# Two-layer mLSTM / differential-attention backbone with a mixture of experts: the first layer's experts taken in turn of few and many blocks, and the second layer's PSUM sums zeroed by ScalarE

**Profile.** How to read it: one execution, slowest core, us unless ns; L and a number is a source line. 1 busy time by engine, 2 the same in 40 slices (tenths; PEclk the granted TensorE clock), 3 DMA queues, 4 the chain that set the end, 5 groups by cost and what they waited for, 6 DMA issues and landing times. The chain is left out here.

```text
span 1747.0 us, 35299 instructions
## 1 busy us (share of the span) xinstructions
PE 1339.1 (77%) x14204; PEld 860.8 (49%) x14205; DVE 663.1 (38%) x1736; ACT 402.8 (23%) x752; POOL 80.7 (5%) x94
## 2 busy tenths in 40 slices
PE   4899997796876776899986398886778696666665
PEld 2577886584443333455544276654544353333333
DVE  1777616764211111122111888168533232211222
ACT  2311113423221111222222413244212121111111
POOL 1000000000000000000002004200000000000000
PEclk7899999999888788999998699998879999999999
DMA  9576217055499999999982644460459999999997
GB/s 359 199 281 225 96 49 289 1 196 241 192 416 418 421 422 420 419 415 414 419 346 61 253 156 163 164 241 16 180 208 423 425 421 421 422 423 421 422 424 292
DMA packets 112568, 514.13 MB, mean 294 GB/s; under 512 B 13845, under 2 KB 15246, under 8 KB 96126
## 3 DMA queue, kind: packets, MB, share of 16 engines
q1 hardware_dynamic: 104066, 502.77, 71.7%
q0 software_dynamic: 8240, 10.50, 1.9%
q10 hardware_dynamic: 204, 0.07, 0.0%
HBM read 497.65 MB, written 15.60 MB: 294 GB/s over the span
## 5 line engine op out<-in xcount | busy, mean ns | idle before, releaser
L1242 PE MATMUL bank<-arena 128*32 128x256 f32 x3008 | 196.2, 414 | 77.7 <-DMA arena<-in_e_w_gu_dram 64.6
L1418 PE MATMUL bank<-arena 128*32 128x256 f32 x2176 | 151.5, 430 | 124.7 <-DMA arena<-in_e_w_gu_dram 118.3
L249 PE MATMUL bank<-place_r 128*128 128x512 f32 x512 | 206.5, 403 | 15.6 <-DVE place_r L244 11.3
L250 PE MATMUL bank<-place_r 128*128 128x512 f32 x512 | 201.6, 394 | 0.0
L251 PE MATMUL bank<-place_r 128*128 128x512 f32 x512 | 201.5, 394 | 0.0
L1242 PEld LDWEIGHTS bank<-arena 128*32 128x32 f32 x3008 | 103.5, 117 | 164.2 <-DMA arena<-in_e_w_gu_dram 80.6
L1418 PEld LDWEIGHTS bank<-arena 128*32 128x32 f32 x2176 | 72.4, 121 | 199.1 <-DMA arena<-in_e_w_gu_dram 135.6
L1296 DVE TENSOR_TENSOR arena<-arena,bank 128x128 f32<-128x128 f32 x47 | 13.5, 288 | 328.9 <-ACT arena L1315 328.9
L249 PEld LDWEIGHTS bank<-place_r 128*128 128x128 f32 x512 | 97.6, 191 | 45.3 <-issue 11.4
L1490 DVE TENSOR_TENSOR arena<-arena,bank 128x128 f32<-128x128 f32 x34 | 9.8, 287 | 260.5 <-ACT arena L1519 260.5
L251 PEld LDWEIGHTS bank<-place_r 128*128 128x128 f32 x512 | 97.3, 190 | 21.3
(11 more groups left out here) (295 smaller groups left out, 1650.1 us busy)
## 6 DMA issues: line engine op xcount, KB each, us to landing
arena<-in_e_w_gu_dram SPq DMA_DIRECT2D x128, 2048.0 KB, 30.6
arena<-in_e_w_dn_dram SPq DMA_DIRECT2D x64, 2048.0 KB, 34.0
arena<-in_ada_w_dram SPq DMA_DIRECT2D x24, 2048.0 KB, 7.9
arena<-in_m_w_in_dram SPq DMA_DIRECT2D x8, 2048.0 KB, 8.3
arena<-in_d_w_in_dram SPq DMA_DIRECT2D x6, 2048.0 KB, 8.1
ys<-S SPq DMA_DIRECT2D x1, 8192.0 KB, 33.7
ys<-arena POOLq DMA_DIRECT2D x47, 128.0 KB, 7.3
arena<-in_m_w_out_dram SPq DMA_DIRECT2D x2, 2048.0 KB, 11.6
```

The lines of the kernel that those rows point to most:

```text
L249: pe.matmul(to, lh, rl, start=start, stop=False)
L250: pe.matmul(to, ll, rh, start=False, stop=False)
L1242: last = pe.matmul(bank[1][32 * q:32 * q + 32, 0:256], lhs, w[:, :, q * P:(q + 1) * P], start=(k == 0), stop=(k == KT - 1), skip_group_che ...
L1418: last = pe.matmul(bank[1][32 * q:32 * q + 32, 0:256], lhs, w[:, :, q * P:(q + 1) * P], start=(k == 0), stop=(k == KT - 1), skip_group_che ...
```

**Old kernel.**

- median of 3 runs: 1751.71 us (1749.74 to 1752.14)
- profiled execution: 1748.67 us, span 1747.0 us
- mean granted TensorE clock: 0.918
- busy: PE / DVE / ACT: 1339.1 us (77%) / 663.1 us (38%) / 402.8 us (23%)
- DMA, layer 0's expert phase: 412 to 425 GB/s from 480 to 900 us
- layer 0's experts, first gate-up matmul to last down matmul: 445.7 to 942.7 us
- layer 1's experts, first gather to last down matmul: 1281.2 to 1736.8 us

**Task.**

```python
def hier_moe(xt, grp_w, grp_b, exp_w, exp_b, w_gu, w_dn):
    n_tok = xt.shape[0]
    gprob = jax.nn.softmax((xt @ grp_w).astype(F32) + grp_b.astype(F32), axis=-1)
    gp_top, g_idx = lax.top_k(gprob, 1)
    elog = ((xt @ exp_w).astype(F32) + exp_b.astype(F32)).reshape(n_tok, N_GROUPS, EXPERTS_PER_GROUP)
    elog_g = elog[jnp.arange(n_tok), g_idx[:, 0]]
    e_val, e_idx = lax.top_k(elog_g, TOP_K)
    gate = (gp_top * jax.nn.softmax(e_val, axis=-1)).reshape(-1)
    eid = (g_idx * EXPERTS_PER_GROUP + e_idx).reshape(-1)
...
    def expert_block(args):
        t_blk, e = args
        xb = xt[t_blk]
        g_, u_ = jnp.split(xb @ w_gu[e], 2, axis=-1)
        return (jax.nn.silu(g_) * u_) @ w_dn[e]
...
    y = y.reshape(cap, -1) * gate_buf[:, None].astype(y.dtype)
    return jax.ops.segment_sum(y, tok_buf, num_segments=n_tok)
```

**Change tried.** In layer 0, `route` also sorts the experts. Each expert gets a key, its number of blocks times 32 less its own number, with a large constant added for experts 0, 1 and 2, so that these stay in front. The rank of an expert is the number of keys above its own. The table `RANKS` says which rank stands at each place: 0, 1, 2, then 17, 3, 18, 4, 19, 5, ... 30, 16, and 31 at the last place. So after the first three an expert of few blocks and one of many take turns, the one with the most blocks at place 4, and the one of the last rank at place 31. `tab` holds counts and first blocks by place, and 32 more entries, which expert stands at each place; SyncE reads those to load the weights. The tokens' slots in `ys` follow the new order. Layer 1 keeps the order of expert numbers.

In layer 1, the four PSUM banks of the sum are zeroed by four ScalarE activations (a copy with scale 0), and TensorE waits for them before its first block.

The diff, cut to its core (the names of new semaphores and comments' lines are left out):

```diff
@@ -53,6 +53,9 @@
 NBMAX = TOK // B
 TMAX = NE + 2 * TOK // B
 YROWS = TMAX * B
+
+FIXED = 3
+PLACES, RANKS, WHO, NCONST = NE + NBMAX, 2 * NE + NBMAX, 3 * NE + NBMAX, 3 * NE + NBMAX + 1
 
 
 
@@ -184,9 +187,9 @@
     sc = sb("sc", [P, KT, 32])
     small = sb("small", [P, 896])
     eps = sb("eps", [P, 1])
-    iot = sb("iot", [P, 96], I32)
-    iof = sb("iof", [P, 96])
-    tab = sb("tab", [1, 2 * NE + 1], I32)
+    iot = sb("iot", [P, NCONST + 1], I32)
+    iof = sb("iof", [P, NCONST + 1])
+    tab = sb("tab", [1, 3 * NE + 1], I32)
     pos = sb("pos", [P, 2, TILES], I32)
     gat = sb("gat", [P, 2, TILES])
     slot_key = sb("slot_key", [P, 2, TILES])
@@ -390,6 +393,13 @@
                 pool.memset(MASK[:, 2, 2 * P:3 * P], NEG).then_inc(const, 1)
                 pool.iota(iot[:, 0:NE], pattern=[[-1, NE]], base=NE, channel_multiplier=0).then_inc(const, 1)
                 pool.iota(iot[:, NE:NE + NBMAX], pattern=[[B, NBMAX]], base=B, channel_multiplier=0).then_inc(const, 1)
+                pool.iota(iot[:, PLACES:PLACES + NE], pattern=[[1, NE]], base=0, channel_multiplier=0).then_inc(const, 1)
+                pool.iota(iot[:, RANKS:RANKS + FIXED], pattern=[[1, FIXED]], base=0, channel_multiplier=0).then_inc(const, 1)
+                half = (NE - FIXED) // 2
+                pool.iota(iot[:, RANKS + FIXED:RANKS + NE - 1].rearrange("p (a b) -> p a b", b=2), pattern=[[1, half], [-half, 2]],
+                          base=FIXED + half, channel_multiplier=0).then_inc(const, 1)
+                pool.iota(iot[:, RANKS + NE - 1:RANKS + NE], pattern=[[1, 1]], base=NE - 1, channel_multiplier=0).then_inc(const, 1)
+                pool.iota(iot[:, WHO:WHO + 1], pattern=[[1, 1]], base=0, channel_multiplier=1).then_inc(const, 1)
                 for at, src in rows[6:]:
                     pool.dma_start(rowv[0:1, at:at + src.shape[1]], src).then_inc(rowp, 16)
                 pool.wait_ge(scr, 3)
@@ -401,8 +411,8 @@
                 dve.memset(eps[:], EPS).then_inc(scr, 1)
                 dve.memset(sc[:], 0.0).then_inc(scr, 1)
                 dve.memset(rw[:], 0.0).then_inc(scr, 1)
-                dve.wait_ge(const, 12)
-                dve.tensor_copy(iof[:, 0:NE + NBMAX], iot[:, 0:NE + NBMAX]).then_inc(scr, 1)
+                dve.wait_ge(const, 17)
+                dve.tensor_copy(iof[:, 0:NCONST], iot[:, 0:NCONST]).then_inc(scr, 1)
                 dve.wait_ge(scr, 4)
                 dve.wait_ge(vt_t, 3)
                 dve.tensor_copy(vT[:, 0, 0:96], bank[0][:, 0:96]).then_inc(vt_r, 1)
@@ -1008,12 +1018,17 @@
         m1, m2, mg, gs, e2, r, t1, t2 = (take(nt) for _ in range(8))
         tot = take(nt, NE)
         ncol, nb, base = take(1), take(1), take(NE)
+        rank_key, rank, place_of, fixed_first = (take(1) for _ in range(4))
+        at_place, behind, ahead = take(NE), take(NE), take(NE)
+        in_order = layer == 0
         key32 = iof[:, 0:NE]
         lgt, lgc = sem(f"route{layer}_logit_rows"), sem(f"route{layer}_logit_rows_copied")
         lgm, dv, ac, cn, pm, nbd, tbm, tbd, rt, re, chain = (sem(f"route{layer}_{n}") for n in (
             "logits", "vector", "scalar", "counts", "prefix", "blocks", "table_mm", "table",
             "row_turned", "row_ready", "chain"))
         gate_mm, gate_copied = sem(f"route{layer}_gate_mm"), sem(f"route{layer}_gate")
+        keys_ready, keys_row, placed, places_row, shares_ready, base_row = (sem(f"route{layer}_{n}") for n in (
+            "keys", "keys_row", "placed", "places_row", "earlier", "base_row"))
         rows = [S1[:, 0, :], S1[:, 1, :], G[:, 0, :], G[:, 1, :]]
         with nc.Block() as block:
             @block.sync
@@ -1055,9 +1070,22 @@
                     last = pe.matmul(bank[2][0:NE, 0:P], cnt[:, j, :], ones[:], start=(j == 0), stop=(j == nt - 1))
                 last.then_inc(pm, 1)
                 pe.wait_ge(nbd, 2)
-                pe.matmul(bank[3][:, 0:NE], bc(nb[0:NE, :], [NE, P]), ident[0:NE, 0:NE], start=True, stop=True)
-                pe.matmul(bank[3][:, NE:2 * NE], bc(nb[0:NE, :], [NE, P]), before[0:NE, 0:NE], start=True, stop=True)
-                pe.matmul(bank[3][:, 2 * NE:2 * NE + 1], bc(nb[0:NE, :], [NE, P]), ones[0:NE, 0:1], start=True, stop=True).then_inc(tbm, 1)
+                if in_order:
+                    pe.wait_ge(keys_ready, 1)
+                    pe.matmul(bank[0][0:NE, 0:NE], bc(rank_key[0:NE, :], [NE, NE]), ident[0:NE, 0:NE], start=True, stop=True).then_inc(keys_row, 1)
+                    pe.matmul(bank[3][:, 2 * NE:2 * NE + 1], bc(nb[0:NE, :], [NE, P]), ones[0:NE, 0:1], start=True, stop=True)
+                    pe.wait_ge(placed, 2)
+                    pe.matmul(bank[2][0:NE, 0:NE], bc(place_of[0:NE, :], [NE, NE]), ident[0:NE, 0:NE], start=True, stop=True).then_inc(places_row, 1)
+                    pe.matmul(bank[3][:, 0:NE], bc(nb[0:NE, :], [NE, P]), at_place[0:NE, :], start=True, stop=True)
+                    pe.matmul(bank[3][:, 2 * NE + 1:3 * NE + 1], bc(iof[0:NE, WHO:WHO + 1], [NE, P]), at_place[0:NE, :], start=True, stop=True)
+                    pe.wait_ge(placed, 3)
+                    pe.matmul(bank[3][:, NE:2 * NE], bc(nb[0:NE, :], [NE, P]), behind[0:NE, :], start=True, stop=True).then_inc(tbm, 1)
+                    pe.wait_ge(shares_ready, 1)
+                    pe.matmul(bank[0][:, 0:NE], bc(nb[0:NE, :], [NE, P]), ahead[0:NE, :], start=True, stop=True).then_inc(base_row, 1)
+                else:
+                    pe.matmul(bank[3][:, 0:NE], bc(nb[0:NE, :], [NE, P]), ident[0:NE, 0:NE], start=True, stop=True)
+                    pe.matmul(bank[3][:, NE:2 * NE], bc(nb[0:NE, :], [NE, P]), before[0:NE, 0:NE], start=True, stop=True)
+                    pe.matmul(bank[3][:, 2 * NE:2 * NE + 1], bc(nb[0:NE, :], [NE, P]), ones[0:NE, 0:1], start=True, stop=True).then_inc(tbm, 1)
 
             @block.scalar
             def _(act):
@@ -1080,6 +1108,8 @@
                 ch = Chain(chain)
                 L = lambda ins: ch.link(dve, ins)
                 w3 = lambda v, n: bc(v.unsqueeze(2), [P, nt, n])
+                if in_order:
+                    L(dve.tensor_scalar(fixed_first[0:NE, :], iof[0:NE, WHO:WHO + 1], float(FIXED), float(NE * NE), ALU.is_lt, ALU.mult))
                 dve.wait_ge(lgt, 1)
                 dve.tensor_copy(S2[:, 0, 0:nt * P], bank[3][:, 0:nt * P]).then_inc(lgc, 1)
                 dve.wait_ge(lgm, 1)
@@ -1128,15 +1158,39 @@
                 dve.wait_ge(nbd, 1)
                 dve.tensor_scalar(tmp[0:NE, 0, 0:NBMAX - 1], iof[0:NE, NE:NE + NBMAX - 1], ncol[0:NE, :], 1.0,
                                   ALU.is_lt, ALU.add, accum_out=nb[0:NE, :]).then_inc(nbd, 1)
+                if in_order:
+                    dve.wait_ge(nbd, 2)
+                    L(dve.tensor_scalar(rank_key[0:NE, :], nb[0:NE, :], float(NE), iof[0:NE, WHO:WHO + 1], ALU.mult, ALU.subtract))
+                    dve.scalar_tensor_tensor(out=rank_key[0:NE, :], in0=fixed_first[0:NE, :], scalar=1.0, in1=rank_key[0:NE, :],
+                                             op0=ALU.mult, op1=ALU.add).then_inc(keys_ready, 1)
                 L(dve.tensor_copy(rk.rearrange("p t n -> p (t n)"), bank[1][:, 0:nt * NE]))
+                if in_order:
+                    dve.wait_ge(keys_row, 1)
+                    L(dve.tensor_scalar(tmp[0:NE, 0, 0:NE], bank[0][0:NE, 0:NE], rank_key[0:NE, :], 0.0, ALU.is_gt, ALU.add,
+                                        accum_out=rank[0:NE, :]))
+                    dve.tensor_scalar(at_place[0:NE, :], iof[0:NE, RANKS:RANKS + NE], rank[0:NE, :], None, ALU.is_equal).then_inc(placed, 1)
+                    dve.wait_ge(placed, 1)
+                    dve.tensor_tensor_reduce(tmp[0:NE, 1, 0:NE], at_place[0:NE, :], iof[0:NE, PLACES:PLACES + NE], 1.0, 0.0,
+                                             ALU.mult, ALU.add, place_of[0:NE, :]).then_inc(placed, 1)
+                    dve.wait_ge(placed, 2)
+                    dve.tensor_scalar(behind[0:NE, :], iof[0:NE, PLACES:PLACES + NE], place_of[0:NE, :], None, ALU.is_gt).then_inc(placed, 1)
                 L(dve.tensor_copy(tot.rearrange("p t n -> p (t n)"), bank[1][:, 128:128 + nt * NE]))
                 for j in range(1, nt):
                     L(dve.tensor_tensor(rk[:, j, :], rk[:, j, :], tot[:, j - 1, :], ALU.add))
                     if j + 1 < nt:
                         L(dve.tensor_tensor(tot[:, j, :], tot[:, j, :], tot[:, j - 1, :], ALU.add))
+                ntab = 2 * NE + 1
+                first_blocks = bank[3][:, NE:2 * NE]
+                if in_order:
+                    ntab = 3 * NE + 1
+                    first_blocks = bank[0][:, 0:NE]
+                    dve.wait_ge(places_row, 1)
+                    dve.tensor_scalar(ahead[0:NE, :], bank[2][0:NE, 0:NE], place_of[0:NE, :], None, ALU.is_gt).then_inc(shares_ready, 1)
                 dve.wait_ge(tbm, 1)
-                dve.tensor_copy(tab[0:1, :], bank[3][0:1, 0:2 * NE + 1]).then_inc(tbd, 1)
```

(29 more changed lines are left out.)

**Estimate beforehand.** Layer 0's expert phase was taken as bound by weight loads to about 910 us, then by the engine's leftover blocks to 942.7. 1751.7 - 25 - 3.5 = 1723 us, stated as 1725 for possible load gaps, range 1717 to 1736.

**Outcome.** Faster: a run takes 1.8% less time than it did.

| | before | after |
|---|---|---|
| median | 1750.72 us (4 runs, 1748.17 to 1752.14) | 1721.76 us (4 runs, 1715.84 to 1722.49) |
| ratio | | 0.9822 (95% interval 0.9801 to 0.9843) |
| profiled execution | 1748.67 us, span 1747.0 us | 1722.49 us, span 1720.9 us |

The account below looks back on a forecast made before the run.

Parts of the forecast that it names:

- gaps between loads: Layer 0's expert phase: some early load gaps possible behind the two three-block experts; forecast put at 1725 instead of 1723 us.
- the second leg of the forecast: Layer 0: a one-block and two-block pair costs the engine about 24 us, against two loads of 15.5 us each.
- The terms of layer 0: Layer 0's expert phase: -32.8 + 5 + 2 + 1 = -25 us.
- a tail of 32.8 us becomes 5: End of layer 0's loads: about four blocks left shrink to one, whose down product takes 3 to 6 us.
- the sort costs 2: Layer 0, before the first weight request: seven vector operations and two more hand-overs to TensorE delay it about 2 us.
- the stores that now fall before the loads' end: Layer 0: about four more result stores fall before the loads' end, costing 1 us.
- The term of layer 1: Start of layer 1's experts: 7.2 us of zeroing matmuls leave the path, 3.5 us given back, net -3.5 us.
- the clock's give-back: Layer 1's first gate-up product: without the zeroing, all of it and more runs at 1.2 GHz, giving back 3.5 us.
- The way to a slower kernel: Layer 0's expert phase: clock stays near 0.75, blocks take 10.8 us, phase ends 13 us later; 1761 us; slower chance 0.04.

**Why the prediction was right in its direction and size, with two terms mis-sized.**

The forecast was 1725 us (1717 to 1736), from -25 us in layer 0, -3.5 us in layer 1 and 2 us allowed for gaps between loads. Measured: 1721.76 us against 1750.72, ratio 0.9822 (0.9801 to 0.9843).

**The main cause: work left behind the last weight load in layer 0.** In the old order the weight loads ended at 909.5 us and TensorE still worked off about four blocks until 942.7 us, 33.2 us; the experts with two and three blocks stood late (TensorE was busy 11.8 to 15.5 us of each 20 us from 500 to 700 us, and 17.7 to 19.5 us from 720 to 900 us). In the new order the last expert has one block, and 4.4 us after the last weights everything is done. From the first weight request to the last down product the phase took 483.6 us before and 458.7 us after, 24.9 us less. With the new order but layer 1's banks still zeroed by matmuls, the kernel took 1728.0 us against 1751.8 for the kernel before. With the whole sort kept and the zeroing on ScalarE, but the experts taken by number again, the phase was back at 483.2 us and the kernel took 1748.7 us, which is the gain of layer 1 less the sort. With the turns run backwards, so that the three-block experts stood near the end, the loads took as long as in the kernel after (453.0 and 454.3 us) but left 16.0 us of work, and the kernel took 1731.5 us.

**That the loads stay saturated** was the second leg of the forecast, and it needs the turn of few and many. With the most blocks first and the same one-block experts at the end, the rate was 320 to 407 GB/s in the ten windows of 20 us from 520 to 720 us while TensorE was busy 17.7 to 18.9 us of each, the loads took 470.6 us instead of 454.3, and the kernel took 1736.1 us beside 1752.7 for the kernel before: slots came free more slowly than weights could come in. In the new order an expert with two or three blocks has a one-block expert before it and behind it, and no window from 480 to 900 us lies under 412 GB/s; the gaps that the forecast allowed for did not come. The Trainium skill, "DMA: Bandwidth & Descriptors", section "Where 436 GB/s comes from", puts the ceiling of the 16 ports at 435 GB/s, and says that for transfers between HBM (where the weights lie) and SBUF (the core's own memory) a limit of about 358 GB/s binds. The windows here, 412 to 423 GB/s at a busy share of 1.0, lie just under the first and well above the second, and the measurement decides.

**The terms of layer 0.** Forecast: a tail of 32.8 us becomes 5, the sort costs 2, the stores that now fall before the loads' end (about four) cost 1; -25 us in sum. Measured: 33.2 becomes 4.4 (-28.8), the first request comes 2.8 us later after the copy of the token counts (30.3 instead of 27.5 us; 1.7 us of it pass before the table is ready), and the loads took 454.3 us instead of 450.4 (+3.9). Together -22.2 us, 3 us short of the forecast. The last term was the mis-sized one. Eight stores of 131 kB came after the loads' end before the change and two after it, so six and not four now fall before it, 1.9 us at 415 GB/s. Over 440 us from the first request the DMA engines moved 415 GB/s instead of 417, which makes the other 2 us; why they did is open.

**The term of layer 1 was too small: 3.5 us forecast, 5.8 us measured.** The step that failed was the clock's give-back. The forecast took the zeroing matmuls as work that brings the granted clock up, so that without them the first block would run longer at the lower level (1.2 GHz). It did not: the first gate-up product took 5.53 us before and 5.65 us after, and the level rose 14.1 us after the first gather before the change (1281.2 to 1295.3 us) and 8.5 us after it (1260.8 to 1269.3 us). The 7.1 us of zeroing matmuls, which contract a single row, had run wholly at the lower level and left it low. When they contracted 128 rows, in one run, they took 5.32 us instead of 7.19 and the first gate-up product behind them 3.66 us. The Trainium skill, "TensorE: Matmul & The Clock Gate", section "What's actually happening", says of the clock that "the default state is throttled, and activity releases the throttle". The 128-row passes agree with that; the one-row passes, in which TensorE was busy without a gap for 7.1 us at the lower level, don't show it. What really kept the gain under 7.1 us was hidden time that came to light: TensorE now waits 0.50 us for ScalarE's copy of the gathered rows, and the gap ahead of the first gate-up product is 1.27 us instead of 0.60. With the 0.12 us that this product took longer, that is the 1.3 us between 7.1 and 5.8. What fills the longer gap is open: VectorE's copy, the last thing named before it, had ended 0.8 us earlier. That the gain of this part reaches the end of the kernel came as forecast: behind the second gate-up product both kernels take 444.7 us.

**The way to a slower kernel did not come.** The forecast's strongest way there was a granted clock near 0.75 through the whole of layer 0's expert phase, because the waits were now spread. In the new order the clock was 1.00 in most windows from 460 to 860 us and 0.91 in the others. And the clock in the middle did not count: the kernel with the sort and the old order had 0.91 and 0.96 at 560 and 640 us where the kernel before had 0.83 and 0.75, and the phase took 483.2 and 483.6 us. There the loads set the pace.

**The sum.** The two misses went opposite ways, 3 us too much in layer 0 and 2.3 us too little in layer 1; that the total came out as near as it did is in part luck. The kernel after also lost 1.4 us ahead of the routing's changed part and 0.5 us between the two layers' experts, so that the spans differ by 26.1 us and not by 28. That point (the copy of the token counts) came between 429.3 and 435.1 us in the eight profiles, without a relation to the change: from 350 us to it the granted clock was 0.95 in the two earliest, 0.90 in the latest and 0.93 or 0.94 in the others.

**What to carry to other kernels.**

Where weights stream through a few slots and the work per load is uneven, two things set the time: what is left to do once the last load has landed, and whether a slot ever comes free too late. Put the cheapest item last, and set the dear ones early but each beside a cheap one; here the first gave most of the gain (the tail of 33 us became 4), and dropping the second took 17 us of it back. Read the tail from short windows: the moment at which the GB/s fall, and the end of the last product behind it.

**What was not expected of the hardware.**

Eight matmul passes of 128x512 that contract one row ran back to back for 7.1 us at the lower clock level, and the level did not rise until 14.1 us after TensorE had begun (14.6 us in a second kernel with them); the same passes over 128 rows, in one run, took 5.32 us, as the level rose within them, and gave the next product its full speed (3.66 us instead of 5.53). So the one-row passes cost their 7.1 us and bought the next product nothing: without them it took 5.65 us, as good as the same. Four ScalarE copies with scale 0 cleared the same banks in 2.13 us beside TensorE's own work.
